# Two expert-weight loads issued when the last turn of the recurrence is staged, in a one-core hybrid block with a mixture of experts

## The chip, the cores and the metric

The kernel runs on one core of a Trainium2 chip. The metric is device time in microseconds (us) of one execution: 2590.49 us, the median of three runs (2588.99 to 2592.03). Engines: TensorE (PE, its weight loads PEld), VectorE (DVE), ScalarE (ACT), GpSimd (POOL), and SyncE (SP), which here only issues DMAs. All weight loads go through SP's one queue, in program order; a wait on SP holds back every load behind it.

## What is computed

The input is 256 tokens of width 1024, all in fp32. Two hybrid layers (convolution, retention and window attention side by side) come first. Then one block with a token mixer and an expert layer:

```
x, ctx = layer_norm(x), layer_norm(ctx)
r, k, v, w, a, g = projections of the token-shifted h
state: s = s * w + (s @ -kk) (kk * a)^T + v k^T        # 256 context tokens, then 256 latent tokens, both directions
y = group_norm(s @ r) + bonus, gated;  f = Re(fft2(...)) mapped per group
x = layer_norm(alpha * x + gt1 * (concat(y, f) @ w_out))
h = x * (1 + sc2) + sh2
experts: top 4 of 32 by h @ w_router; out += gate * (swiglu(h @ w1[e] + b1[e]) @ w2[e] + b2[e])
x = layer_norm(alpha * x + gt2 * out)
```

The expert weights w1 and w2 are 32 times 12 MB, and all of them are read.

## The kernel before, in words

The program has three parts that share SBUF: the hybrid layers, the mixer and the experts. The buffers of one part lie over those of the part before it, so a load for the experts may start only when the mixer's data in that place has been read for the last time.

**The recurrence.** The state recurrence of the mixer runs in 8 turns of 64 tokens: turns 0 to 3 over the context, turns 4 to 7 over the latent tokens. In each turn TensorE does some 700 small matmuls (`halves`, L1612), and DVE, ACT and POOL move the results between them. DVE stages the operands of a turn in `stage` (L2359), during the turn before it. Part 1 of `stage` multiplies the learning rates `iclr` and the keys `kd` by the decays `incl` (L2373, L2374); two of the four decay arrays lie in the tile `squares`. After staging, it raises the signal `staged`. So when turn 7 has been staged, late in turn 6, `squares` and `iclr` have no reader left.

**The mixer's loads.** `mixer_loads` (L1356) is SP's part. Once turn 7 is staged it loads a last 512 KB of the output projection into `kk` (L1374). Then SP waits for `y_kept`, the end of turn 7, and loads the upper rows of the output projection, 2 MB, over the recurrence's own ring buffers (L1379).

**The experts' loads.** An expert is six units of 2 MB: units 0 to 3 are w1, 4 and 5 are w2. `moe_loads` (L2721) fills 11 buffers in rotation; unit n goes to buffer n modulo 11. The first 11 units (expert 0, and five units of expert 16) are loaded by `early`, each group behind the signal that frees its buffers: units 0 to 3 right after the upper rows, unit 4 after `gn_log`, units 5 and 6 after `cat_ready`, units 7 and 8 after `mo_done` (behind nine small loads of lists and biases), units 9 and 10 after `x_part`. From unit 11 on, each load first waits for `e_unit`, the signal of TensorE that it has used up the unit that was in that buffer. Buffer 1 is `ring2[1]`, which lies over `squares`; buffer 2 is `extra[:, 2]`, which lies over `iclr`. (The profile's rows write `ring` for both `ring` and `ring2`.)

**TensorE after the recurrence.** The order is: group norm of the result (L1857, L1861), output projection (L1872), layer norm (L1887, L1898), router (L2810), ranking and gathering of tokens (L2824 to L2912), and then the expert passes. In a pass `landed(j)` waits for the unit, then L2973 (a pass with 64 slots) or L2981 (32 slots) multiplies by w1 and L3024 or L3030 by w2.

**Signals of the landings.** Each buffer has a signal that counts its landings. For the buffers whose signal is not taken over from the mixer, SP first adds a constant to the semaphore (`e_ahead`), so that all counts are in step.

Of the kernel before, what the change touches and what calls it, by code (L numbers as in the profile page):

```python
# [1355 lines left out]
def mixer_loads(sp, nc, g, moe):  # L1356
    for n, u in enumerate(IN_ORDER):
        if n == RING:
            sp.wait_ge(g["y_out"].sem, g["y_out"].at(None, DEPTH * Y_PAIRS))
            moe_early_loads(sp, nc, moe)  # L1360
        if n >= RING:
            sp.wait_ge(g["p_done"].sem, g["p_done"].at(None, IN_DONE[n - RING]))
        else:

            sp.wait_ge(g["y_done"].sem, g["y_done"].at(DEPTH - 1, OUT_Y[len(OUT_Y) - RING + n]))
        src = g["w_in2"][0, :, u * UNIT:(u + 1) * UNIT]
        sp.dma_start(g["ring"][:, n % RING], src.rearrange("(k p) n -> p k n", p=P)).then_inc(
            g["landed_b"][n % RING].sem, g["landed_b"][n % RING].one())

    half, last = NC * P, (DC - 1) * P  # L1370
    sp.dma_start(g["w_spectrum"][:, :, :], g["w_out2"][0, half:last, :].rearrange("(k p) n -> p k n", p=P)).then_inc(
        g["spectrum_in"].sem, g["spectrum_in"].one())
    sp.wait_ge(g["staged"].sem, g["staged"].at(2 * STEPS - 1, 1))
    sp.dma_start(g["kk"][:, :, T:2 * T], g["w_out2"][0, last:D, :].rearrange("p (c n) -> p c n", c=NC)).then_inc(  # L1374
        g["spectrum_in"].sem, g["spectrum_in"].one())

    sp.wait_ge(g["y_kept"].sem, g["y_kept"].at(STEPS - 1, 1))
    s = IN_UNITS % RING
    sp.dma_start(upper_rows(g), g["w_out2"][0, 0:half, :].rearrange("(k p) n -> p k n", p=P)).then_inc(  # L1379
        g["landed_b"][s].sem, g["landed_b"][s].one())  # L1380


def upper_rows(g):

    return g["ring"][:, IN_UNITS % RING].rearrange("p a b -> p (a b)").rearrange("p (k n) -> p k n", k=NC)
# [1153 lines left out]
E_UNITS = 6  # L2539
# [15 lines left out]
BUFFERS = 11  # L2555
# [149 lines left out]
def moe_turns(eng, g):  # L2705

    eng.wait_ge(g["turns_set"].sem, g["turns_set"].at(None, 1))
    return eng.value_load(g["turns"][0:1, 0:1], min_val=PASSES, max_val=JOBS - 1)


def moe_unit(sp, g, e, j, slot):

    if j < 4:
        rows = g["w1"][0, bass.ds(e, 1), (j // 2) * 4 * P:(j // 2 + 1) * 4 * P, :]
        src = rows.rearrange("o (p c) n -> p (o c) n", c=4)[:, 2 * (j % 2):2 * (j % 2) + 2, :]
        return sp.dma_start(slot.rearrange("p (c n) -> p c n", c=2), src)
    rows = g["w2"][0, bass.ds(e, 1), (j - 4) * 4 * P:(j - 3) * 4 * P, :]
    return sp.dma_start(slot.rearrange("p (c n) -> p c n", c=4), rows.rearrange("o (p c) n -> p (o c) n", c=4))


def moe_loads(sp, nc, g, mixer):  # L2721

    def load(n, e):
        landed = g["e_landed"][n % BUFFERS]
        moe_unit(sp, g, e, n % E_UNITS, g["buffers"][n % BUFFERS]).then_inc(landed.sem, landed.unit)

    def early(n):
        load(n, (0, KEPT)[n // E_UNITS])

    for sem, n in g["e_ahead"]:  # L2730
        sp.sem_inc(sem, n)
    for n in range(4):
        early(n)
    sp.wait_ge(mixer["gn_log"].sem, mixer["gn_log"].at(None, 4))
    early(4)
    sp.wait_ge(mixer["cat_ready"].sem, mixer["cat_ready"].at(None, 2))
    early(5)
    early(6)
    sp.wait_ge(g["mo_done"].sem, g["mo_done"].at(None, 4))
    sp.dma_start(g["lists"][:, 0:LIST_WIDTH], g["lists_dram"]).then_inc(g["late_in"].sem, g["late_in"].one())  # L2740
    for name, width in (("b2", D // GROUPS), ("b1", 2 * D_FF // GROUPS)):
        for q in range(GROUPS):
            sp.dma_start(g[name][q * N_EXPERTS:(q + 1) * N_EXPERTS, :],
                         g[name + "_dram"][0, :, q * width:(q + 1) * width]).then_inc(g["late_in"].sem, g["late_in"].one())
    early(7)
    early(8)
    sp.wait_ge(g["x_part"].sem, g["x_part"].at(None, DC))
    early(9)
    early(10)

    for n in range(BUFFERS, BEFORE_LOOP):
        old = n - BUFFERS
        sp.wait_ge(g["e_unit"].sem, g["e_unit"].at(USED_BY[old // E_UNITS], old % E_UNITS + 1))
        t = LOADED[n // E_UNITS]
        if t == 1:
            load(n, KEPT)
            continue
        if n % E_UNITS == 0:
            if t == 2:
                sp.wait_ge(g["jobs_set"].sem, g["jobs_set"].at(None, 1))  # L2760
            e = sp.value_load(g["jobs"][0:1, t:t + 1], min_val=0, max_val=N_EXPERTS - 1)
        load(n, e)

    turns = moe_turns(sp, g)
    with sp.Fori(LAST, turns) as t:
        e = sp.value_load(g["jobs"][0:1, bass.ds(t, 1)], min_val=0, max_val=N_EXPERTS - 1)
        for j in range(E_UNITS):
            sp.wait_ge(g["e_unit"].sem, t * E_UNITS + (j + 1))
            load(BEFORE_LOOP + j, e)


def moe_early_loads(sp, nc, g):

    a = MOE_CONST["b_router"][0]
    for dst, src in ((g["moec"][:, 0:a], g["moe_const_dram"]), (g["moec"][:, a:], g["moe_par_dram"]),
                     (g["wr"][:, :, :], g["w_router"][0].rearrange("(k p) e -> p k e", p=P))):
        sp.dma_start(dst, src).then_inc(g["moe_in"].sem, g["moe_in"].one())
# [561 lines left out]
def program(nc, w, out):  # L3339
    with ExitStack() as ctx:  # L3340
# [52 lines left out]
        @block.sync  # L3393
        def _(sp):
            sp.dma_start(shared["xT"][:, :, :], shared["x"]).then_inc(shared["x_in"].sem, shared["x_in"].one())
            sp.dma_start(shared["shared_cons"][:, :], shared["cons_dram"][:, 0:SHARED_CONST]).then_inc(
                shared["ones_in"].sem, shared["ones_in"].one())
            for l in each_turn(hyb, DEPTH, layer_names):
                hybrid_loads(sp, nc, hyb, l)
            mixer_loads(sp, nc, mix, moe)  # L3400
            moe_loads(sp, nc, moe, mix)

            for i in range(4):
                sp.wait_ge(moe["x_done"].sem, moe["x_done"].at(None, 2 * i + 2))
                sp.dma_start(out[:, 2 * i:2 * i + 2, :], shared["xT"][:, 2 * i:2 * i + 2, :]).then_inc(out_done.sem, out_done.one())
            sp.wait_ge(out_done.sem, out_done.at(None, 4))
# [79 lines left out]
```

## Time and profile before

| what | us |
|---|---|
| median of three runs | 2590.49 |
| lowest and highest run | 2588.99, 2592.03 |
| the profiled execution: its span, first to last instruction | 2586.8 |
| PE busy | 2352.1 (91%) |
| DVE busy | 972.0 (38%) |
| ACT busy | 516.7 (20%) |
| the last turns of the recurrence, output projection, router | about 1480 to 1660 |
| the expert passes | about 1660 to 2570 |

Of the profiled execution the page gives the span alone; its own time is one of about the runs' size, and the runs' median lies 3.7 us above the span. Busy shares are averages over three very different parts. In the profile's forty slices, one slice is 64.7 us; times in the views are counted from the span's start.

### The profile page before, as it was taken

Reading aid. Unit: us, or ns where it says so; the run is one execution under the profiler, and the core shown is the slowest. Engines: PE = TensorE matmul, PEld = TensorE weight load, DVE = VectorE, ACT = ScalarE, POOL = GpSimd, SP = SyncE. Lnnn points to the kernel's source line nnn. Section 1 sums busy time; section 2 is a strip of 40 time slices with the busy share of each in tenths; the row PEclk is TensorE's granted clock in tenths of the full one; section 3 lists DMA queues with packets and bytes.
Section 4 is the critical chain, followed back from the end, with each engine's and each line's share of the span. In section 5 each row is a group of like instructions: output and inputs, shape, how many; then the busy total and the mean of one; then the engine's idle time right before and its main releaser. Section 6 shows DMA issues by size and latency. Waiting matters only on the chain.

```text
span 2586.8 us, 44102 instructions
## 1 busy us (share of the span) xinstructions
PE 2352.1 (91%) x19540; PEld 1645.6 (64%) x19540; DVE 972.0 (38%) x2057; ACT 516.7 (20%) x1134; POOL 124.4 (5%) x113
## 2 busy tenths in 40 slices
PE   8999999999999999999997798899788799778776
PEld 7888878888888887888887677533233233222223
DVE  2896363312398445322475654311111111111112
ACT  2111233300101223320234434211011011110001
POOL 0004000000001300000002321000000000000000
PEclk9999999999999999999999999999999999999998
DMA  7555333343555422326430003899999999999996
GB/s 267 206 197 194 120 108 107 122 154 139 201 208 211 163 98 98 130 103 226 160 119 3 4 4 140 355 422 427 428 427 428 428 428 428 428 428 428 428 428 257
DMA packets 136782, 624.02 MB, mean 241 GB/s; under 512 B 6801, under 2 KB 9233, under 8 KB 111633
## 3 DMA queue, kind: packets, MB, share of 16 engines
q1 hardware_dynamic: 136320, 620.87, 60.4%
q8 instruction: 154, 2.52, 0.4%
q10 hardware_dynamic: 272, 0.34, 0.0%
q14 instruction: 36, 0.29, 0.0%
HBM read 620.14 MB, written 1.05 MB: 240 GB/s over the span
## 4 chain that ended last, share of the span: by engine, by line
PE 73%; DMA 21%; ACT 2%; DVE 2%; issue 1%; SPq 0%; ACTq 0%; DVEq 0%
PE bank L284 26%; DMA extra<-in_w 12%; DMA ring<-in_w 9%; PE bank L515 6%; PE bank L1612 5%; PE bank L537 4%; PE bank L1563 4%; PE bank L2973 4%; PE bank L302 4%; PE bank L3024 2%; PE bank L2981 2%; PE bank L1872 1%; PE bank L413 1%; PE bank L3030 1%; PE bank L2902 1%
## 5 line engine op out<-in xcount | busy, mean ns | idle before, releaser
L284 PE MATMUL bank<-hT,ring 128*128 128x256 f32 x3008 | 661.7, 380 | 0.0
L284 PEld LDWEIGHTS bank<-hT,ring 128*128 128x128 f32 x3008 | 568.3, 190 | 82.7 <-issue 6.5
L916 DVE SCALAR_TENSOR_TENSOR a_buf<-v_pad,par,a_buf 128x256 f32<-128x256 f32 x480 | 191.3, 479 | 0.0
L1612 PE MATMUL bank<-ring 64*64 64x64 f32 (+1 forms) x5696 | 134.8, 230 | 27.9 <-issue 11.8
L2973 PE MATMUL bank<-ring,h_sel 128*64 128x512 f32 x576 | 135.3, 616 | 25.5 <-DMA ring<-in_w 25.5
L3281 DVE TENSOR_SCALAR early_late<-bank 128x256 f32<-128x256 f32 x34 | 14.4, 425 | 382.9 <-PE bank L2973 381.2
L1612 PEld LDWEIGHTS bank<-ring 64*64 64x64 f32 x5696 | 121.9, 138 | 43.9 <-issue 15.0
L3294 DVE TENSOR_SCALAR early_late<-bank 128x256 f32<-128x256 f32 x16 | 6.8, 425 | 367.3 <-PE bank L2981 367.3
L2973 PEld LDWEIGHTS bank<-ring,h_sel 128*64 128x64 f32 x576 | 42.0, 140 | 117.1 <-issue 84.7
L2981 PE MATMUL bank<-ring,h_sel 128*32 128x512 f32 x544 | 78.4, 691 | 40.8 <-DMA ring<-in_w 40.8
L537 PE MATMUL bank<-ro,ring 128*128 128x256 f32 x512 | 111.4, 379 | 0.0
L537 PEld LDWEIGHTS bank<-ro,ring 128*128 128x128 f32 x512 | 97.0, 190 | 13.8 <-issue 0.8
L2973 PE MATMUL bank<-extra,h_sel 128*64 128x512 f32 x400 | 92.2, 605 | 14.8 <-DMA extra<-in_w 14.8
L1563 PE MATMUL bank<-stack,ring 128*128 128x256 f32 x480 | 104.5, 379 | 0.0
L1563 PEld LDWEIGHTS bank<-stack,ring 128*128 128x128 f32 x480 | 91.1, 190 | 12.7 <-issue 0.3
L2981 PE MATMUL bank<-extra,h_sel 128*32 128x512 f32 x400 | 58.7, 705 | 30.5 <-DMA extra<-in_w 30.5
L2981 PEld LDWEIGHTS bank<-ring,h_sel 128*32 128x32 f32 x544 | 15.2, 117 | 98.7 <-DMA ring<-in_w 62.6
L2973 PEld LDWEIGHTS bank<-extra,h_sel 128*64 128x64 f32 x400 | 28.9, 138 | 76.6 <-issue 58.3
L1439 POOL TENSOR_TENSOR ring<-ring,mcons 128x256 f32<-128x256 f32 x80 | 62.4, 816 | 253.6 <-DVE ring L2385 253.6
L3103 ACT ACTIVATE early_late<-early_late 128x256 f32<-128x256 f32 x34 | 14.2, 417 | 302.5 <-DVE early_late L3281 302.5
L3024 PE MATMUL bank<-ring,hid_turned 128*64 128x512 f32 x304 | 68.1, 595 | 6.9 <-ACT hid_turned L3119 6.9
L2981 PEld LDWEIGHTS bank<-extra,h_sel 128*32 128x32 f32 x400 | 11.6, 121 | 75.2 <-DMA extra<-in_w 45.2
(518 smaller groups left out, 3057.2 us busy)
## 6 DMA issues: line engine op xcount, KB each, us to landing
ring<-in_w SPq DMA_DIRECT2D x105, 2048.0 KB, 48.1
extra<-in_w SPq DMA_DIRECT2D x70, 2048.0 KB, 48.0
ring<-in_w_in SPq DMA_DIRECT2D x66, 2048.0 KB, 7.9
last_buffer<-in_w SPq DMA_DIRECT2D x17, 2048.0 KB, 48.1
ring<-in_w_ada SPq DMA_DIRECT2D x12, 2048.0 KB, 8.1
ring<-in_w_ret_out SPq DMA_DIRECT2D x8, 2048.0 KB, 7.8
ring<-in_w_out SPq DMA_DIRECT2D x5, 2048.0 KB, 7.8
ring<-in_w_conv_out SPq DMA_DIRECT2D x4, 2048.0 KB, 8.1
```

Source lines behind the costliest of these rows:

```text
L284: mm = nc.tensor.matmul(out[:, j, :], w[:, k, col + j * P:col + (j + 1) * P], rhs[:, k, :], start=(k == 0), stop=(k == DC - 1))
L302: mm = nc.tensor.matmul(g["bank"][b][:, 0, :], lhs[:, k, :], rhs[:, k, :], start=(k == 0 and not more), stop=(k == DC // 2 - 1), skip_grou ...
L413: mm = nc.tensor.matmul(g["bank"][5 + v // 2][:, v % 2, :], g["rv"][:, j, h * RET_V + v * P:h * RET_V + (v + 1) * P], g["weighed"][:, h % ...
L515: mm = nc.tensor.matmul(out[:, j, :], ws[k // DC][:, k % DC, cols + j * P:cols + (j + 1) * P], rhs[:, k, :], start=(k == 0), stop=(k == n ...
L537: mm = nc.tensor.matmul(out[:, j, :], w[:, k, col:col + P], g["ro"][:, row * DC + k, :], start=(row == 0 and j == 0 and k == 0), stop=(row ...
L916: ins = nc.vector.scalar_tensor_tensor(out=y[:, c, :], in0=v[:, c, t:t + T], scalar=w, in1=y[:, c, :], op0=ALU.mult, op1=ALU.add)
L1439: nc.gpsimd.tensor_tensor(g["cut"][:, k, d * NC:(d + 1) * NC, :], g["MP"][:, d * NC:(d + 1) * NC, :], row(mask[:, k, d, :], NC), ALU.mult) ...
L1563: mm = nc.tensor.matmul(flat[(q + 3) % 4][:, 0:T], w[:, k, j * P:(j + 1) * P], g["stack"][:, k, lo:lo + T], start=(k == 0), stop=(k == DC ...
L1612: mm = nc.tensor.matmul(out[at:at + 64], lhsT[lo:lo + 64], rhs[lo:lo + 64], start=start, stop=stop, skip_group_check=not (start and stop))
L2973: mm = nc.tensor.matmul(half(flat[4 + b], side), rows[:, c, j // 2, :], w[:, at:at + UNIT], start=False, stop=final)
L2981: mm = nc.tensor.matmul(quarter(flat[4], q), rows[:, c, j // 2, :], w[:, at:at + UNIT], start=(j == 0 and k == 0), stop=final)
L3024: mm = nc.tensor.matmul(half(flat[7], side), rows[:, c, j, :], w[:, at:at + UNIT], start=(j == 0 and c == 0), stop=(j == 1 and c == 3))
```

## The change

SP's program changes, and no other engine's. Two of the first four expert units, units 1 and 2, are loaded inside `mixer_loads`, behind the 512 KB load into `kk` and ahead of the wait for `y_kept`. The constants of `e_ahead` are added there too. `moe_loads` then loads only units 0 and 3 at the place where it loaded 0 to 3.

```diff
@@ mixer_loads
     sp.wait_ge(g["staged"].sem, g["staged"].at(2 * STEPS - 1, 1))
     sp.dma_start(g["kk"][:, :, T:2 * T], g["w_out2"][0, last:D, :].rearrange("p (c n) -> p c n", c=NC)).then_inc(
         g["spectrum_in"].sem, g["spectrum_in"].one())
+
+    for sem, n in moe["e_ahead"]:
+        sp.sem_inc(sem, n)
+    for n in (1, 2):
+        moe_unit_load(sp, moe, n, 0)
 
     sp.wait_ge(g["y_kept"].sem, g["y_kept"].at(STEPS - 1, 1))
...
+def moe_unit_load(sp, g, n, e):
+
+    landed = g["e_landed"][n % BUFFERS]
+    moe_unit(sp, g, e, n % E_UNITS, g["buffers"][n % BUFFERS]).then_inc(landed.sem, landed.unit)
+
+
 def moe_loads(sp, nc, g, mixer):
 
     def load(n, e):
-        landed = g["e_landed"][n % BUFFERS]
-        moe_unit(sp, g, e, n % E_UNITS, g["buffers"][n % BUFFERS]).then_inc(landed.sem, landed.unit)
+        moe_unit_load(sp, g, n, e)
 
     def early(n):
         load(n, (0, KEPT)[n // E_UNITS])
 
-    for sem, n in g["e_ahead"]:
-        sp.sem_inc(sem, n)
-    for n in range(4):
+    for n in (0, 3):
         early(n)
     sp.wait_ge(mixer["gn_log"].sem, mixer["gn_log"].at(None, 4))
```

SP's queue at the end of the recurrence, before (`staged` is raised when turn 7 is staged, `y_kept` when it has ended):

```order
L1367 DMA ring<-in_w_in2 128x8x512 [waits p_done] x5
L1371 DMA w_spectrum<-in_w_out2 128x3x1024
L1374 DMA kk<-in_w_out2 128x4x256 [waits staged]
L1379 DMA ring<-in_w_out2 128x4x1024 [waits y_kept]
L2716 DMA ring<-in_w1 128x4096
```

And now:

```order
L1367 DMA ring<-in_w_in2 128x8x512 [waits p_done] x5
L1371 DMA w_spectrum<-in_w_out2 128x3x1024
L1374 DMA kk<-in_w_out2 128x4x256 [waits staged]
L2721 DMA ring2<-in_w1 128x4096
L2721 DMA extra<-in_w1 128x4096
L1384 DMA ring<-in_w_out2 128x4x1024 [waits y_kept]
```

Units 1 (`ring2`) and 2 (`extra`) now stand between the two loads of the output projection and carry no wait of their own.

The same queue behind the upper rows, before, from unit 0 to the lists:

```order
L2716 DMA ring<-in_w1 128x4096
L2716 DMA ring2<-in_w1 128x4096
L2716 DMA extra<-in_w1 128x4096 x2
L2718 DMA ring2<-in_w2 128x4096 [waits gn_log]
L2718 DMA extra<-in_w2 128x4096 [waits cat_ready]
L2716 DMA ring<-in_w1 128x4096
L2740 DMA hid_turned<-in_lists_dram 128x331 [waits mo_done]
```

And now:

```order
L2721 DMA ring<-in_w1 128x4096
L2721 DMA extra<-in_w1 128x4096
L2723 DMA ring2<-in_w2 128x4096 [waits gn_log]
L2723 DMA extra<-in_w2 128x4096 [waits cat_ready]
L2721 DMA ring<-in_w1 128x4096
L2748 DMA hid_turned<-in_lists_dram 128x331 [waits mo_done]
```

Two loads have left this place; the waits of units 4, 5, 6 and of the lists stand as before, and so does all that follows.

## Rows read from the trace of the kernel before

**Rows 1.** The page: the core's DMA engines in 40 slices; the chain by engine.

```profile
DMA  7555333343555422326430003899999999999996
GB/s 267 206 197 194 120 108 107 122 154 139 201 208 211 163 98 98 130 103 226 160 119 3 4 4 140 355 422 427 428 427 428 428 428 428 428 428 428 428 428 257
...
PE 73%; DMA 21%; ACT 2%; DVE 2%; issue 1%; SPq 0%; ACTq 0%; DVEq 0%
```

**Rows 2.** Stretches: length; busy PE, PEld, DVE, ACT, POOL; PEclk; DMA share; GB/s.

```profile
1600.00:1640.00 40.00, 37.47 (x166) 30.92 (x165) 17.00 (x35) 12.40 (x17) 0.77 (x2) 1.00 1.02 418
1658.00:1660.00 2.00, 2.00 (x16) 1.54 (x19) 1.11 (x7) 0.60 (x2) 0.00 (x0) 0.89 0.35 147
1660.00:1664.00 4.00, 4.00 (x24) 1.06 (x16) 0.35 (x2) 4.00 (x11) 0.00 (x0) 1.00 0.04 10
1664.00:1690.00 26.00, 25.27 (x144) 11.06 (x144) 5.47 (x19) 4.16 (x7) 0.00 (x0) 1.00 0.87 339
1690.00:1790.00 100.00, 97.08 (x706) 37.30 (x704) 13.18 (x42) 12.25 (x27) 0.00 (x0) 1.00 1.01 428
```

**Rows 3.** SP's DMA issues in order of time: start, length, line, transfer.

```profile
1561.43 0.58 SPq L1374 DMA_DIRECT2D kk<-in_w_out  x1
1595.40 0.37 SPq L1379 DMA_DIRECT2D ring<-in_w_out  x1
1596.32 0.92 SPq L2716 DMA_DIRECT2D ring<-in_w  x2
...
1603.31 0.33 SPq L2718 DMA_DIRECT2D ring<-in_w  x1
1616.13 0.33 SPq L2718 DMA_DIRECT2D extra<-in_w  x1
...
1632.05 0.33 SPq L2740 DMA_DIRECT2D hid_turned<-in_lists_dram  x1
...
1636.14 0.90 SPq L2716 DMA_DIRECT2D ring<-in_w  x2
1644.61 0.33 SPq L2716 DMA_DIRECT2D extra<-in_w  x1
...
1664.43 0.33 SPq L2718 DMA_DIRECT2D ring<-in_w  x1
```

**Rows 4.** What TensorE waited for between 1596 and 1810: first and last of eight.

```profile
PE bank L2810 <- ACT early_late L3056: 4.1, 1, 4.1
PE bank L3024 <- ACT hid_turned L3119: 2.7, 4, 0.7
...
PE bank L2902 <- DVE sel L3210: 0.5, 1, 0.5
```

**Rows 5.** TensorE in order of time: units 0, 1, 2 and 3; first wait for data.

```profile
1660.74 3.65 PE L2973 MATMUL bank<-ring,h_sel 128*64 128x512 f32 x16
...
1667.10 3.65 PE L2973 MATMUL bank<-ring,h_sel 128*64 128x512 f32 x16
1670.58 7.04 PE L2973 MATMUL bank<-extra,h_sel 128*64 128x512 f32 x32
...
1814.16 1.92 PE L2981 MATMUL bank<-ring,h_sel 128*32 128x512 f32 x16 [1.05 <-DMA ring<-in_w]
```

**Rows 6.** DMA issues, 1555 to 1600: size of one, us from issue to landing.

```profile
ring<-in_w_out SPq DMA_DIRECT2D x1, 2048.0 KB, 7.7
kk<-in_w_out SPq DMA_DIRECT2D x1, 512.0 KB, 5.0
```

**Rows 7.** Queue of instruction transfers, 1500 to 1540, then 1596 to 1636: packets, MB, share.

```profile
q8 instruction: 10, 0.16, 1.7%
...
q8 instruction: 1, 0.02, 0.2%
```

**Rows 8.** The recurrence's densest stretch, columns as in Rows 2.

```profile
1520.00:1540.00 20.00, 18.79 (x690) 16.52 (x688) 9.84 (x28) 6.72 (x22) 1.81 (x3) 1.00 0.01 4
```

**Rows 9.** Equal matmuls, the DMA engines full (L1872) and less busy (L1563).

```profile
L1872 PE MATMUL bank<-stack,w_spectrum x48: 379/379/379, 1602.4 to 1615.6; 128*128 128x256 f32 x48
...
L1563 PE MATMUL bank<-stack,ring x480: 379/379/483, 1254.6 to 1367.6; 128*128 128x256 f32 x160
```

## Prediction

> **What bounds the kernel now.** I began with the slices of the whole span [rows 1]. The DMA engines are empty in slices 22 to 24 (about 1360 to 1550 us, the recurrence), and from slice 27 on they are at 9 and move 427 to 428 GB/s until the last slice. The chain gives PE 73% and DMA 21%. So the last 900 us are a stream of weights at a constant rate, and the end comes at the moment when that stream starts to run without gaps, plus the bytes still to come, over 428 GB/s. On this view alone, 4 MB moved into the empty stretch are 4 MB less for the stream.
>
> The question is what sets the moment at which the stream runs without gaps. The stretches answer it [rows 2]: the engines are full from 1600, fall to 0.35 between 1658 and 1660 and to 0.04 between 1660 and 1664, reach 0.87 on average until 1690, and are full from there. So the stream runs dry before it starts for good. SP's issues say why [rows 3]: units 9 and 10 go out at 1644.61, all 11 buffers are then given away, and unit 11 goes out at 1664.43. It had to wait until TensorE had used up unit 0, whose multiplications run from 1660.74 for 3.65 us [rows 5].
>
> What holds TensorE before that is the third view. Between 1596 and 1810 it waits eight times for something, and each time for ACT or DVE, 4.1 us at most; no weight and no other transfer is among them [rows 4]. The first wait for data comes at 1814.16 [rows 5]. In this whole stretch TensorE's own chain (output projection, layer norm, router, first two passes) is the bound, and the loads wait for it.
>
> **The change part by part.** One unit is 2048 KB, 2.10 MB, which takes 4.90 us at 428 GB/s [rows 2, 6]; two are 9.8 us.
>
> *Added late in turn 6.* The 512 KB for `kk` go out at 1561.43 and land 5.0 us later [rows 3, 6]. The two units go out right behind, at about 1562, and land by about 1574 (1564 plus 9.8). SP then waits for `y_kept` until 1595.40 as before, so its two issues cost nothing, and the upper rows, issued then, find the queue empty as before. Margin: 21 us. Even late by two whole units the upper rows would do no harm: they land 7.7 us after their issue, at 1603.1 [rows 3, 6], and TensorE takes them at about 1616, after the projection of the other rows, whose last matmuls begin at 1615.6 [rows 9].
>
> The cost of these 10 us of traffic is to be paid, if at all, by turns 6 and 7, which are a chain of small steps on TensorE, ACT and DVE. Turns with 4 MB of traffic are not in the trace, so I bound it. Below: nothing; a gain is excluded, since no step of the recurrence reads these units. The nearest row for the arithmetic: equal matmuls take 379 ns with the DMA engines full and 379 ns with them less busy [rows 9]. The nearest rows for TensorE's instructions: in turns 4 and 5 the instruction queue moves 10 packets of 16 KB in 40 us, one every 4 us, each busy for 1.7% of 16 times 40 us over 10, or 1.1 us; with the engines full the one packet takes 0.2% of that, 1.3 us [rows 7]. So a packet is no slower under full load, give or take the rounding of the share. Above: the two or three packets that fall into these 10 us are served only after the units, as if in one line; TensorE would then be out of instructions for 9.8 us less the 4 us of one packet in hand, some 6 us. I take 0, as the rows of both kinds read alike under load, and keep 6 us as the upper end.
>
> *Taken away after 1595.* The queue now holds the upper rows and units 0 and 3, then 4, 5 and 6: six transfers in place of eight. Starting at about 1597, the first four end near 1616.5; units 5 and 6, issued from 1616.13, end near 1626. Then the queue is empty until the lists go out at 1632.05, for that is when `mo_done` comes, and TensorE's projection is no faster. Units 7 and 8 go out at 1636.14 as before, 9 and 10 at 1644.61 as before [rows 3]. Started near 1638, those four end near 1657.5, where they ended near 1659 before. So of the 9.8 us saved some 7 come back as an empty queue between 1626 and 1633, most of the rest behind the small loads, and 1 us or so is left at the end, where the stream is dry until 1664.43 in any case.
>
> *What is late next.* Unit 11 still waits for TensorE. Units 11 to 18 are then issued at TensorE's pace, and from 1690 the stream is full with the same bytes ahead of it. Units 1 and 2 are first used at 1667.10 and 1670.58 [rows 5], long after they landed in either version; that they come 40 us earlier helps no one. The constants added to semaphores are a few instructions of an SP that waits anyway.
>
> Sum: 0 for the added loads (up to 6), 0 for the loads taken away, 0 at the refill. The profiled execution spans 2586.8 us; the runs' median is 3.7 above it, and I leave that as it is: 2590.5.
>
> **A rule against this reading.** By the rows the DMA engines have no work for some 5 us ahead of the refill [rows 2], so bytes taken from before it do not shorten the stream. The Trainium skill, Perfetto Trace Analysis, "Optimization Strategy", says that a kernel with several regimes may gain from interleaving them. Here that would mean loading in the recurrence what the expert stage is bound by, and by it the sum would be 9.8 us lower. That is the first rival below.
>
> **The rivals.**
>
> *The stream is shortened: faster by 9.8 us, 2580.7.* For it: the chain of the last 900 us is DMA, and the moved bytes belong to it [rows 1]. It needs a queue that never runs dry between 1595 and 1690. Against it: 0.35 and 0.04 between 1658 and 1664, and an issue that waits for TensorE [rows 2, 3]. A part of it would remain if TensorE's first pass began earlier, but nothing that it waits for before 1660 is a load [rows 4]. Chance 0.07.
>
> *TensorE starves late in turn 6: slower by 6 us, 2596.5.* The place is 1562 to 1574, the mechanism the packets of instructions held up behind the units, the price the 6 us above. It decides as soon as a packet comes later than the 4 us of work that one packet holds. For it: the recurrence uses instructions far faster than any stretch in which the DMA engines were full, 690 matmuls in 20 us [rows 8] against 166 in 40 us [rows 2], so the trace never tried this. Against it: the packet times under load [rows 7]. Any delay here goes into the end in full, as turn 7 leads to the router and to the refill. Chance 0.08. The Trainium skill, DMA: Bandwidth & Descriptors, "Queues, rings and completion order", has each DMA engine change between its queues packet by packet in turn; by that rule a packet of instructions waits for one packet of weights and not for two units, and this rival would come to nothing. No run here shows that order directly.
>
> *The units are not early.* If buffers or queue kept them back until 1595, the time would be 2590.5 as well; this changes no chance.
>
> **How the numbers follow.** A measurement of this kernel can tell about 0.2%, 5.2 us, from no change. No change, with at most some 3 us lost in turn 7: 0.85. The first rival alone is faster by over 0.2%, 0.07; the second alone slower, 0.08. The forecast is that of the likeliest, 2590.5. The range goes from 2587.0 (the lowest run of 2588.99, less the 1 us of the earlier end and a spread of 1) to 2596.5 (the upper end of the unknown cost), and leaves out the first rival.
>
> **What would show it.** Right: the two units issued near 1562 and landed by 1575; the start of L1857 near 1595.4; a new gap in the DMA engines near 1626 to 1633; the first unit with `e_unit` issued near 1664.4; full from 1690. Wrong: that issue, or the first full stretch, moved by more than 3 us either way; or a new wait for instructions on TensorE between 1562 and 1575.

## The result and the profile after

The changed kernel takes 2598.24 us (median of 20 runs, 2592.52 to 2603.30), the kernel before 2592.06 us (20 runs, 2587.59 to 2598.09). The ratio is 1.0023 [1.0016, 1.0031]: slower by 6.0 us, 4.1 to 8.0. The forecast was 2590.5, no change; of the 7.7 us between it and the result, 1.6 lie in the median of three runs from which it started (2590.49, where 20 runs give 2592.06). What came is the second rival, at 0.08: TensorE runs out of instructions late in turn 6.

The profiled execution spans 2596.7 us. SP's issues of the changed kernel:

```profile
1563.95 0.58 SPq L1374 DMA_DIRECT2D kk<-in_w_out  x1
1565.07 0.34 SPq L2721 DMA_DIRECT2D ring<-in_w  x1
1565.46 0.42 SPq L2721 DMA_DIRECT2D extra<-in_w  x1
1601.93 0.38 SPq L1384 DMA_DIRECT2D ring<-in_w_out  x1
...
1638.58 0.33 SPq L2748 DMA_DIRECT2D hid_turned<-in_lists_dram  x1
...
1670.28 0.33 SPq L2723 DMA_DIRECT2D ring<-in_w  x1
```

Against [rows 3], the load into `kk` is 2.5 us late, of which 2.0 have come up by 427 us, in the hybrid layers (more on this below). From it to the upper rows, the end of turn 7, there are now 37.98 us, where there were 33.97. From the upper rows to unit 11 there are 68.35, where there were 69.03. So the time is lost between 1564 and 1602. The stretches of the changed kernel, columns as in [rows 2], show where in it, and what became of the stream:

```profile
1566.00:1568.00 2.00, 2.00 (x118) 1.89 (x112) 0.73 (x3) 0.66 (x2) 0.23 (x1) 1.00 1.13 384
1568.00:1570.00 2.00, 0.89 (x61) 0.75 (x51) 1.93 (x7) 0.00 (x0) 2.00 (x3) 1.00 1.00 377
1570.00:1572.00 2.00, 0.00 (x0) 0.00 (x0) 0.34 (x2) 0.00 (x0) 2.00 (x4) 0.84 0.97 393
1572.00:1574.00 2.00, 0.45 (x16) 0.45 (x20) 0.00 (x0) 0.00 (x0) 2.00 (x4) 0.50 1.01 426
1574.00:1576.00 2.00, 1.47 (x56) 1.32 (x52) 0.66 (x2) 1.21 (x4) 1.04 (x2) 0.50 0.98 418
1576.00:1578.00 2.00, 2.00 (x56) 2.00 (x59) 0.76 (x3) 0.66 (x2) 0.00 (x0) 0.50 0.70 295
1578.00:1580.00 2.00, 1.94 (x39) 1.32 (x36) 1.29 (x2) 0.00 (x0) 0.00 (x0) 0.95 0.09 29
1636.00:1638.00 2.00, 2.00 (x11) 1.75 (x10) 0.00 (x0) 0.00 (x0) 0.00 (x0) 1.00 0.00 0
1664.00:1670.00 6.00, 6.00 (x36) 2.45 (x36) 1.46 (x8) 4.91 (x12) 0.00 (x0) 1.00 0.03 10
1696.00:1796.00 100.00, 97.07 (x706) 37.38 (x704) 13.16 (x42) 12.27 (x27) 0.00 (x0) 1.00 1.01 428
```

While the two units move at 377 to 426 GB/s, TensorE does nothing from 1570 to 1572 and little until 1574, and its granted clock is then 0.50 (1.2 GHz) until 1578. Later all is as forecast, only 6 us later: an empty queue (0.00 at 1636), dry engines ahead of the refill (0.03), then the full stream at 428 GB/s. TensorE in order of time says what it waited for:

```profile
1565.66 3.22 PE L1617 MATMUL bank<-ring 64*64 64x64 f32 x169 [0.63 <-ACT ring L2049]
1573.55 0.81 PE L1617 MATMUL bank<-ring 64*64 64x64 f32 x20 [4.66 <-issue]
1574.13 0.31 PE L1684 MATMUL bank<-shared_cons,ring 64*64 64x64 f32 x1
1574.14 0.32 PE L1617 MATMUL bank<-ring 64*64 64x64 f32 x3
1574.24 1.08 PE L1684 MATMUL bank<-shared_cons,ring 64*64 64x64 f32 x31
1575.84 2.67 PE L1617 MATMUL bank<-ring 64*64 64x64 f32 x64 [0.53 <-ACT ring L2054]
```

"issue" is a wait for which no signal and no data is to be seen. It comes after 169 equal matmuls in one go. The same place in the kernel before:

```profile
1563.87 3.33 PE L1612 MATMUL bank<-ring 64*64 64x64 f32 x169 [0.63 <-ACT ring L2044]
1568.56 0.52 PE L1612 MATMUL bank<-ring 64*64 64x64 f32 x20 [1.36 <-issue]
...
1568.96 0.64 PE L1679 MATMUL bank<-shared_cons,ring 64*64 64x64 f32 x31
1570.52 1.57 PE L1612 MATMUL bank<-ring 64*64 64x64 f32 x64 [0.91 <-ACT ring L2049]
```

The wait grew by 3.3 us. What followed it at half the clock grew by 0.3 (the 20), 0.4 (the 31 of `shared_cons`) and 1.1 us (the 64): 5.1 in all, of which 0.4 came back from a shorter wait for ACT. That is 4.7, beside the 4.0 us by which the end of turn 7 is late against the load into `kk`. The 0.7 between them lies ahead of the wait: the 169 matmuls begin 2.44 us after the load into `kk` before, and 1.71 now. All other waits of this kind in turn 7 and just ahead of it sum to 1.2 us before and 1.1 after.

The queue of instruction transfers in the 20 us around it, 1560 to 1580 of the kernel before and then 1562 to 1582 of the changed one, columns as in [rows 7]:

```profile
q8 instruction: 5, 0.08, 1.9%
```

```profile
q8 instruction: 4, 0.07, 1.3%
```

One packet fewer in the same time (the second profiles of either kernel give 5 and 4 as well). In stretches of 2 us the packets of the kernel before lie in those from 1560, 1564, 1568, 1572 and 1576, so one in every 4 us. In the changed kernel none lies between 1564 and 1570, one between 1570 and 1572. The wait for instructions ends soon after. At one packet in 4 us the next one was due near 1568, some 1 us after the weights began to move; the records of the single packets have it begin at 1571.13.

### The profile page after: what moved, and what is told of

Same layout as the page of the kernel before. It is cut to its first block, busy times and chain, and to the rows that moved or that the text cites. A ratio compares the mean times of both kernels' runs of the same rounds, so it can differ in the third digit from the quotient of the medians.

```text
span 2596.7 us, 44102 instructions
## 1 busy us (share of the span) xinstructions
PE 2351.2 (91%) x19540; PEld 1648.0 (63%) x19540; DVE 971.3 (37%) x2057; ACT 517.0 (20%) x1134; POOL 123.9 (5%) x113
## 4 chain that ended last, share of the span: by engine, by line
PE 73%; DMA 21%; ACT 2%; DVE 2%; issue 1%; SPq 0%; ACTq 0%; DVEq 0%
PE bank L284 26%; DMA extra<-in_w 11%; DMA ring<-in_w 10%; PE bank L515 6%; PE bank L1617 5%; PE bank L537 4%; PE bank L1568 4%; PE bank L2981 4%; PE bank L302 4%; PE bank L3032 2%; PE bank L2989 2%; PE bank L3038 1%; PE bank L1877 1%; PE bank L413 1%; PE bank L2929 1%
## 5 line engine op out<-in xcount | busy, mean ns | idle before, releaser
L3289 DVE TENSOR_SCALAR early_late<-bank 128x256 f32<-128x256 f32 x34 | 14.4, 425 | 383.6 <-PE bank L2981 381.8
L515 PE MATMUL bank<-decays,ring 128*128 128x256 f32 x256 | 55.8, 380 | 3.2 <-DVE decays L1099 3.2
```

Of the source, the lines that this page charges most:

```text
L515: mm = nc.tensor.matmul(out[:, j, :], ws[k // DC][:, k % DC, cols + j * P:cols + (j + 1) * P], rhs[:, k, :], start=(k == 0), stop=(k == n ...
```

## The experiments

Each kernel runs beside the kernel before on the same chip. The theory to be tested: packets of instructions come late when weights are under way, and the recurrence has no reserve of them. Its rivals: the bytes themselves (more bytes, more loss); the place in turn 6; the order of the small matmuls and packets, which any shift would change; something other than the loads; and a gain of the early landing that hides part of the loss.

The measure in the trace is the stretch from the load into `kk` to the upper rows, as worked out above from SP's issues. "Waits" are TensorE's waits for "issue" in it and just ahead of it, as sum and longest. Each row's stretch is that of one profile, and two profiles of the change differ by 2.2 us, so rows closer than that are not told apart by it.

| kernel | time, us (its before) | ratio | stretch | waits |
|---|---|---|---|---|
| before | | | 33.97 | 2.5, 1.4 |
| before, profiled again | | | 33.31 | 1.6, 0.6 |
| units behind unit 6 | 2591.86 (2590.84) | 1.0009 [0.9999, 1.0019] | 32.91 | 1.6, 0.9 |
| the change | 2598.24 (2592.06) | 1.0023 [1.0016, 1.0031] | 37.98 | 5.7, 4.7 |
| the change, again | 2596.88 (2589.95) | 1.0023 [1.0013, 1.0032] | 40.15 | 8.0, 6.7 |
| one unit | 2594.83 (2589.95) | 1.0021 [1.0010, 1.0031] | 37.54 | 3.8, 3.3 |
| eight pieces at once | 2597.61 (2589.95) | 1.0028 [1.0016, 1.0041] | 37.83 | 4.5, 3.7 |
| eight pieces, spread | 2597.36 (2589.95) | 1.0024 [1.0012, 1.0036] | 39.79 | 6.0, 2.8 |
| behind the dense piece | 2597.70 (2590.84) | 1.0024 [1.0016, 1.0033] | 37.91 | 4.5, 2.9 |
| shifted by 128 | 2608.39 (2590.84) | 1.0073 [1.0061, 1.0086] | 43.08 | 7.5, 3.5 |
| half of the DMA engines | 2602.56 (2588.71) | 1.0048 [1.0035, 1.0062] | 48.21 | 13.2, 8.2 |
| before, shifted by 64 | 2591.50 (2588.71) | 1.0016 [1.0007, 1.0025] | 33.42 | 1.6, 1.4 |

What ties the waits to the packets is their distance in time. In ten of the twelve profiles (all but the two shifted ones) the wait behind the 169 matmuls stands at the same place. There the last two packets of instructions ahead of the wait's end begin 3.5 to 9.4 us apart, and the wait is this distance less 2.6 to 3.1 us: 4.01 and 1.36 us before, 6.16 and 3.28 with one unit, 7.47 and 4.66 in the change, 9.39 and 6.66 in its second profile. In all ten it ends 1.3 to 1.5 us after the later packet has moved.

**The change again.** Nothing edited.

> The changed kernel once more, beside the others. Theory 1 (TensorE's instruction packets come late behind the two units, at the end of turn 6): again one wait for instructions of 4 to 5 us near the end of turn 6 in place of 1.4, the time from the load into kk to the start of L1862 about 38 us in place of 34, and 4 to 8 us more than the kernel before in the timed rounds. Theory 2 (4 MB written while turns run slow the engines' own instructions): the same time, but longer matmuls, ACT and DVE instructions, and no long wait in one place. Theory 3 (the loss lies in the experts' stream, not in the recurrence): turn 7 as before, the stream from the first refill to the end 4 us longer.

The place of the wait, in its trace:

```profile
1567.20 3.22 PE L1617 MATMUL bank<-ring 64*64 64x64 f32 x169 [0.63 <-ACT ring L2049]
1577.08 0.81 PE L1617 MATMUL bank<-ring 64*64 64x64 f32 x20 [6.66 <-issue]
```

Same place, same 20 matmuls, 6.66 us. The wait is longer than the 4 to 5 us expected. Over both profiles of the change the stretch is 39.07 us on average; over the three in which no unit moves in it (both of before, and the one with the units behind unit 6) 33.40. The difference, 5.7 us, is of the size of the loss in the measured times (6.0, from 4.1 to 8.0).

**One unit instead of two.**

```diff
-    for n in (1, 2):
-        moe_unit_load(sp, moe, n, 0)
+    moe_unit_load(sp, moe, 1, 0)
...
-    for n in (0, 3):
+    for n in (0, 2, 3):
```

> Only unit 1 (2 MB) goes out early, unit 2 stays behind the upper rows. Theory 1, if instruction packets wait for all that is queued: the wait at the end of turn 6 is between 1.4 and 4.7 us, some 1.5 to 3 us, and the kernel is 1 to 3 us slower than before; if they wait for a fixed number of packets of weights ahead of them, the full 4 to 5 us and the full loss. Theory 2: half of the loss. Theory 3: between none and half.

```profile
1571.95 0.90 PE L1616 MATMUL bank<-ring 64*64 64x64 f32 x21 [3.28 <-issue]
```

One unit costs 4.9 us (2.6 to 8.0), where both cost 6.9 in the same rounds. Its stretch is 4.1 us above the 33.40, those of the two profiles of the change 4.6 and 6.8; its wait is 1.9 us above the 1.36, theirs 3.3 and 5.3. So half the bytes keep half of the loss or more; whether the price follows the bytes is not settled by this run.

**Eight pieces at once.** Both units as loads of 512 KB, 4 KB to a partition, back to back; the constants of `e_ahead` for these two buffers lowered to suit.

```diff
-        moe_unit_load(sp, moe, n, 0)
+        for i in range(4):
+            moe_unit_piece(sp, moe, n, i)
```

> Both units early, in eight loads of 512 KB (pieces of 4 KB for each partition in place of 16 KB), all issued at the same place one behind the other. Theory 1, if what counts is the number of packets ahead: the wait shrinks to some 1.4 to 2.5 us, as packets of weights are a quarter of the size. If what counts are the bytes in the queue: 4 to 5 us as in the change, or more. Theory 2 and 3: as the change.

```profile
1575.22 0.81 PE L1619 MATMUL bank<-ring 64*64 64x64 f32 x20 [3.66 <-issue]
```

Smaller pieces don't help when they stand in line: 1.0028. The wait of 3.66 us lies between what the two forms of the theory expected (1.4 to 2.5, and 4 to 5).

**Eight pieces, spread.** The same pieces, each behind a step of turn 7.

```diff
+    after = ((), ("x_ready", 2), ("x0_set", 2), ("x_next", 2), ("x_next", 4), ("x_next", 6), ("x_next", 8), ("u_out", 2))
+    for k, mark in enumerate(after):
+        if mark:
+            sp.wait_ge(g[mark[0]].sem, g[mark[0]].at(turn, mark[1]))
+        moe_unit_piece(sp, moe, 1 + k // 4, k % 4)
```

> The same eight loads of 512 KB, one at the place of the change and seven more, each behind a signal of turn 7, so that they lie some 4 us apart until turn 7 ends. Theory 1: no wait above the 1.4 us of before, no fall of the clock, and the time of the kernel before within 0.1%. Theory 2: the loss of the change, as the same bytes are written while turns run. Theory 3: the loss of the change.

The waits for instructions in its turn 7:

```profile
1575.05 0.81 PE L1622 MATMUL bank<-ring 64*64 64x64 f32 x20 [2.83 <-issue]
1589.13 0.27 PE L1670 MATMUL bank<-shared_cons,ring 64*64 64x64 f32 x2 [0.81 <-issue]
1593.84 1.38 PE L1622 MATMUL bank<-ring 64*64 64x64 f32 x71 [0.42 <-issue]
1598.67 1.03 PE L1622 MATMUL bank<-ring 64*64 64x64 f32 x45 [1.07 <-issue]
1603.55 0.45 PE L1622 MATMUL bank<-ring 64*64 64x64 f32 x14 [0.67 <-issue]
```

I had held that pieces with pauses between them would cost nothing. They cost as much as the whole: one wait of 2.8 us and several of about 1 us or less, 39.79 in all. From 1567 on its packets begin 3.5 to 5.9 us apart, where those of the kernel before begin 3.7 to 4.2 apart from 1558 on. So turn 7 has no reserve to speak of, and the small delays add up.

**The units behind unit 6.** The kernel before, with units 1 and 2 loaded later instead of earlier.

```diff
-    for n in range(4):
+    for n in (0, 3):
         early(n)
...
     early(6)
+    early(1)
+    early(2)
```

> The opposite of the change: units 1 and 2 are loaded later than in the kernel before, behind unit 6. My prediction's term (the expert units are on no one's path before 1660, early or late): no wait of TensorE for data before about 1800, the first refill at the same distance from the end of turn 7 (69 us), the time of the kernel before within 0.1%. Theory of the instruction packets: the same, since nothing is loaded while the recurrence runs. If an earlier landing did shorten the stream, this one would be longer by some 5 to 10 us.

TensorE's first wait for data, to be held against [rows 5]:

```profile
1813.96 1.92 PE L2983 MATMUL bank<-ring,h_sel 128*32 128x512 f32 x16 [0.85 <-DMA ring<-in_w]
```

The units go out some 20 us later than before, and nothing can be measured of it. So when these units land isn't what bounds the kernel, as the prediction had it, and I see no gain in the change that hides part of the loss (from the upper rows to unit 11 it takes 67.92 us here, 68.35 in the change).

**Behind the dense piece.** Both units whole, but behind a step of turn 7.

```diff
+    sp.wait_ge(g["x0_set"].sem, g["x0_set"].at(2 * STEPS - 1, 2))
     for n in (1, 2):
         moe_unit_load(sp, moe, n, 0)
```

> Both units whole, but only after the first transposed block of turn 7 is set, some 8 us later than in the change. Theory 1: the wait at the end of turn 6 is back at 1.3 us, and the packets of instructions that fall into the next 10 us come late instead: new waits of 1 to 5 us in all within turn 7, and a loss of 0.05% to 0.25%. If only the dense end of turn 6 runs short of instructions: no loss, within 0.1% of the kernel before.

```profile
1573.80 0.52 PE L1618 MATMUL bank<-ring 64*64 64x64 f32 x20 [1.17 <-issue]
...
1583.99 0.68 PE L1618 MATMUL bank<-ring 64*64 64x64 f32 x29 [2.89 <-issue]
```

The wait at the end of turn 6 is back at 1.17 us, as without the change, and a new one of 2.89 stands behind the loads, in turn 7. The packet ahead of that wait begins 6.82 us after the one before it. The wait follows the loads, not a place in the program. The loss is the same, 1.0024.

**Shifted by 128.** The change, with 128 small instructions (`pe.sem_inc`) at TensorE's start, so that each packet holds other matmuls.

```diff
+            for _ in range(128):
+                pe.sem_inc(pad.sem, 1)
```

> The change, with 128 increments of an unused semaphore at the start of TensorE's program, where it waits 10 us for the first input: all later instructions of TensorE move by half a packet of 16 KB (at 64 bytes each, if a packet of instructions is 256 of them). Theory 1 (the wait is for a packet of instructions): the wait at the end of turn 6 no longer stands 20 matmuls ahead of the transposes of L1684 but some 50 to 70 matmuls away from there, and its length changes, 2 to 6 us. If something else that TensorE needs at this step is late: the same wait at the same matmul.

```profile
20.62 3.42 PE L356 MATMUL bank<-b_buf,shared_cons 128*128 128x256 f32 x8 [20.62 <-issue]
...
1581.77 1.45 PE L1617 MATMUL bank<-ring 64*64 64x64 f32 x84 [1.79 <-issue]
1588.54 2.63 PE L1617 MATMUL bank<-ring 64*64 64x64 f32 x56 [3.54 <-issue]
```

The long wait left the 20 matmuls and came, in two parts, ahead of others. That speaks for packets, but the edit isn't clean: its instructions delay the start themselves (20.62 us in place of 10.96), and the stretch grew by 9.7 us over the 33.40, more than in the change, for which I have no reason to give.

**Before, profiled again; before, shifted by 64.** Neither moves a load.

> The kernel before once more, for a second profile. All theories: from the load into kk to the upper rows 34 us, the wait for instructions at the end of turn 6 some 1.4 us, from the upper rows to the first refill 69 us. The start of the load into kk may differ by some us from the first profile, as other parts of the program differ from run to run.

> The kernel before, with 64 increments of an unused semaphore at the start of TensorE's program, which the wait for the first input should cover (128 of them took some 20.6 us there, the first input comes after 11). It moves the borders of the packets of instructions by a quarter of a packet, with no weights under way. If the dense ends of the turns run on the edge of their supply, the waits for instructions of the recurrence move and their sum of about 13 us changes by 1 to 4 us either way, and the time with it; if only weights under way make packets late, the same time within 0.1%.

The first gave one run, 2595.4 us, of which the profile spans 2593.6. The stretch is 33.31 and 33.42 us. A shift without loads costs the recurrence nothing. The 64 instructions cost 2.8 us elsewhere (1.0016); where is not settled.

**Half of the DMA engines.** Each unit as sixteen loads of 8 partitions, so that only half of the DMA engines work on it.

```diff
-        moe_unit_load(sp, moe, n, 0)
+        for i in range(16):
+            moe_unit_slice(sp, moe, n, i)
```

> Both units early at the place of the change, each as 16 loads of 8 partitions, so that only half of the DMA engines should work (share 0.5 in the stretches, some 215 GB/s, landed after about 20 us, still ahead of the end of turn 7). If a packet of instructions is late because the DMA engine that carries it is busy with the units, the packets either travel on the other half, and then their distance stays at 4 us, the wait at the end of turn 6 is 1.3 us and the time that of before within 0.1%; or they travel on the busy half, and then the waits are as in the change or longer, over 20 us. If they are late because of the bytes that come from memory, at half the rate some half of the loss, whichever engines work.

Stretches, then TensorE's waits:

```profile
1576.00:1580.00 4.00, 3.96 (x164) 3.44 (x164) 1.48 (x5) 1.87 (x6) 0.00 (x0) 1.00 0.57 98
1588.00:1592.00 4.00, 1.97 (x55) 1.42 (x54) 1.42 (x4) 0.48 (x2) 0.00 (x0) 0.98 0.42 70
1592.00:1600.00 8.00, 1.78 (x51) 1.78 (x52) 0.00 (x0) 0.66 (x2) 0.00 (x0) 0.50 0.52 104
```

```profile
1569.95 0.52 PE L1620 MATMUL bank<-ring 64*64 64x64 f32 x20 [2.17 <-issue]
1598.22 1.76 PE L1620 MATMUL bank<-ring 64*64 64x64 f32 x45 [8.19 <-issue]
1606.89 0.70 PE L1620 MATMUL bank<-ring 64*64 64x64 f32 x14 [2.84 <-issue]
```

And the instruction packets from 1564 to 1584, then from 1584 to 1604:

```profile
q8 instruction: 5, 0.08, 1.8%
...
q8 instruction: 2, 0.03, 0.9%
```

The loads now move at 70 to 104 GB/s, a sixth to a quarter of the rate and less than half of the 215 I had expected. In the records of the single transfers eight pieces of 16 KB are under way at a time for 36 of some 45 us, as the edit means it, but one takes 1.3 us on average, where it takes 0.65 in the change. With the same bytes, under way for 45 us in place of 13, the loss is twice as large. So the price isn't set by the bytes, and memory bandwidth isn't what the packets lack. Five packets begin 3.7 to 4.8 us apart, with a wait of 2.17 us at most, though the loads are moving, and then two in 20 us, 11.7 and 8.7 us after the one before. This fits packets that wait in line on a DMA engine that carries weights, and pass freely on another. Which engine carried which packet I did not see, so this last step is argued, not shown.

No version beat both kernels.

## Why the prediction was wrong, point by point

**What bounds the kernel: held.** The stream is dry before it starts for good, and unit 11 waits for TensorE: 0.03 at 1664 to 1670, a refill 68.35 us after the upper rows. Between 1602 and 1816 TensorE has the same eight waits as in [rows 4], none for a DMA, and it first waits for data at 1819.73, 5.6 us later than before. So the rival with 9.8 us of gain fell for the reason given. The run with the units behind unit 6 shows the same from the other side. (Slice 27 of [rows 1] moves 422 GB/s and not 427 to 428, which changes nothing here.)

**What was taken away after 1595: held.** The queue is empty between unit 6 and the lists (0.00 at 1636), as forecast for 1626 to 1633, plus 6.5 us of delay. The upper rows weren't held up.

**What was added late in turn 6: failed.** The step reads "The cost of these 10 us of traffic is to be paid, if at all, by turns 6 and 7 … I take 0, as the rows of both kinds read alike under load". The units landed at about 1574.9 and 1579.9 (9.8 and 14.4 us after their issues), where I had 1574. For the matmuls themselves the 0 held: with the engines full from 1566 to 1568, at the full granted clock, TensorE did 118 of them in 2 us. For the instructions I read in a row what it doesn't say. The busy share of the instruction queue [rows 7] tells how long a packet takes once it moves. It doesn't tell how late it begins to move. In the stretch with full engines TensorE needed one packet in 40 us, and lateness of some us there would have left no mark. In the recurrence there was no reserve to absorb it, and the page of the kernel before says so: its small matmuls wait 11.8 us for "issue", with the DMA engines almost idle.

```profile
L1612 PE MATMUL bank<-ring 64*64 64x64 f32 (+1 forms) x5696 | 134.8, 230 | 27.9 <-issue 11.8
```

The prediction's own rival named what was missing: no stretch of the trace had dense small matmuls and full engines together [rows 8]. With such a gap the upper end deserved far more than 0.08.

**The size of the upper end: right by luck.** I had reckoned 9.8 us of both units less the 4 us of one packet in hand. One unit should then cost 0.9 us, and it costs 4.9 (2.6 to 8.0). Neither term held: the packet was not late by 9.8 us, but began 7.5 and 9.4 us after the one before it, where 3.5 to 4.0 are usual at this place, and what TensorE had in hand there was 2.6 to 3.1 us, not 4. The measured parts are the growth of the wait, 3.3 us in the first profile of the change and 5.3 in the second, and then some 6 us at a granted clock of 0.50 (1.2 GHz), which I had not counted: TensorE had stood still for 4.7 us before.

**The rule on arbitration: misread.** I took the Trainium skill, DMA: Bandwidth & Descriptors, "Queues, rings and completion order", to say that a packet of instructions waits for one small piece of weights. The section has an engine drain a whole packet of one ring before it changes, of typically 9 to 17 descriptors and at most 64. The units move in pieces of 16 KB, 128 to a unit, or eight for each of the 16 engines if they share alike; at a sixteenth of 428 GB/s one takes some 0.6 us. If a piece is a descriptor, nine of them take 5.5 us, an estimate by this page. That is the size of the waits with whole units (3.3, 4.7 and 6.7 us), so by the rule as the page has it the rival does not come to nothing. For pieces of a quarter the estimate is 1.4 us: the spread pieces agree in most waits (0.4 to 1.1, one 2.8), the pieces in line do not (3.7). Whether several loads in line count as one packet, no run here shows.

**What stays open.** The order in which a DMA engine serves instructions and weights, which packet travels on which engine, and why two profiles of one kernel differ by 2 us here. That the packets come late, and that the waits grow with it, is counted in the traces; that they wait behind weights in an engine's line is a reading that fits these runs, and no more than that.

## What to carry to other kernels

An empty DMA queue isn't free time for loads if TensorE runs many short matmuls there: its instructions come by the core's DMA engines too, and neither smaller nor spread pieces avoided the delay. Before moving a load forward, see whether the stream that it belongs to runs dry before it starts for good; here it did, so the move could gain nothing and any cost showed in full. And of a busy share ask what it measures: the length of a packet says nothing of how late it came, above all in a stretch that had no need of it.

## What I had not expected of the hardware

**The wait for instructions is there without loads.** In turns 6 and 7 dense pieces end in waits of 0.2 to 1.4 us in both profiles of the kernel before. The Trainium skill, Runtime: NRT & Kernel Launch, "Instruction fetch mechanics", has instructions refilled in blocks of 16 KiB, with the cost of a boundary mostly hidden. The trace agrees on the size (5 packets, 0.08 MB) but not on the cost in dense matmuls: 1.4 us with idle DMA engines, up to 8.2 with loads.

**The end of the kernel has two forms.** The profiles' spans differ by 9.9 us, not 6. Of that, 2.5 lie ahead of the load into `kk`, as in the second profile of the kernel before (issued at 1564.68 there), and 4.8 behind the issue of the last weight. In the changed kernel TensorE waits for the last unit, and the matmuls after it run at the lower clock (granted 0.50 from 2575 to 2580, where it was 1.00 in the first profile of before):

```profile
2570.15 2.40 PE L3038 MATMUL bank<-ring,hid_turned 128*32 128x256 f32 x32 [2.40 <-DMA ring<-in_w]
...
2575.78 6.64 PE L3048 MATMUL bank<-xT,shared_cons 128*128 128x256 f32 x16 [0.56 <-DVE xT L3321]
```

The kernel before, profiled again, shows the same without any change:

```profile
2567.05 2.85 PE L3030 MATMUL bank<-ring,hid_turned 128*32 128x256 f32 x32 [2.91 <-DMA ring<-in_w]
...
2573.12 6.19 PE L3040 MATMUL bank<-xT,shared_cons 128*128 128x256 f32 x16 [0.55 <-DVE xT L3313]
```

In the first profile of before these 16 matmuls took 3.72 us. The long form appears in 4 of the 12 profiles, two with the change as it is and two without a load in the recurrence, so it is not put down to the change; how often it comes in the timed runs is not known, and a part of the 6.0 us could lie in it. A difference of two single profiles has to be cut into stretches before any of it is ascribed.
